# One ring of 19 slots of 1 MiB for all weights of a two-layer decoder with a mixture of experts

## The chip, the cores and the metric

The kernel runs on one core of a Trainium2 chip. The metric is the device time of one launch in microseconds. Everything is float32.

## The reference

Two layers, 256 tokens, width 1024. Each layer has a part with attention and a part with 32 experts, of which each token uses two.

```python
for l in range(DEPTH):                                   # DEPTH = 2
    h = rms_norm(x, norm1_g[l])
    proj = h @ w_in[l]                                   # 1024 x 3072
    o_da = diff_attention(...)                           # softmax attention, difference of two maps
    o_sb = stick_breaking_attention(...)
    x = x + jnp.concatenate([o_da, o_sb], axis=-1) @ w_out[l]      # 1024 x 1024
    h2 = rms_norm(x, norm2_g[l])
    x = x + hierarchical_moe(h2, ...)
...
# hierarchical_moe: top-1 group of 4, then top-2 experts of its 8; combine holds the two weights
hg = jnp.einsum('sd,edf->sef', hs, w_gate)               # 32 experts, 1024 x 256 each
hu = jnp.einsum('sd,edf->sef', hs, w_up)
act = jax.nn.silu(hg) * hu * combine.astype(hs.dtype)[..., None]
return jnp.einsum('sef,efd->sd', act, w_down)            # 32 experts, 256 x 1024 each
```

## The kernel before

The weights are far larger than on-chip memory, so they stream in: per layer six blocks of w_in and two of w_out (2 MiB each), then 96 expert matrices (gate, up, down) of 1 MiB each. The experts are worked through in 8 sets of 4. In a set each expert has 32 token slots, so the 4 experts fill 128 columns; a set with more than 32 tokens for one expert takes a second round, which reads the same weights again. The trace shows 18 rounds in the 16 sets of both layers: the seventh set (number 6) of each layer has the second round. TensorE does, for a set: gate and up, the gather of the next set's tokens, the transposition of the activations, down, and the scatter into x.

Before the change, gate and up live in six and a half places of 2 MiB, down in a buffer of its own of 4 MiB. Down of set g is loaded after down of set g-1 has been used, and behind it in the same queue stand most of gate and up of set g+1; the fourth gate of a set is loaded when gate and up of the set before it are done. The loops over sets are loops of the program, two sets to an iteration.

Of the kernel before, what the change touches and what calls it, by code (L numbers as in the profile page):

```python
# [24 lines left out]
ALU = mybir.AluOpType  # L25
ACT = mybir.ActivationFunctionType
AX = mybir.AxisListType

P = 128
D = 1024  # L30
# [24 lines left out]
BLOCKS = len(ORDER) + 2  # L55
SLOTS_W = 6
SIDE = SLOTS_W
SLOT = KC * HALF
UNITS = BLOCKS + EXPERTS


def block_slot(l, i):

    a, b = ((0, 1), (4, 5)) if l % 2 == 0 else ((4, 5), (0, 1))
    return (a + b + (2, 3) + a)[i]
# [6 lines left out]


def lane_slot(l, g, j):


    if j < 2:
        return block_slot(l, 2 + j - 2 * (g % 2))
    return SIDE if j == 2 and g % 2 else j


def up_at(l, g, j):


    return (SLOTS_W + 1) * SLOT if j == 3 and g % 2 else lane_slot(l, g, j) * SLOT + SLOT // 2


def last_down_at(l, j):


    return (2 if j < 2 else block_slot(l, 3)) * SLOT + (j % 2) * (SLOT // 2)

# [40 lines left out]
def decoder(nc, const, x, norm1_g, w_in, q_norm_g, k_norm_g, lambda_q1, lambda_k1, lambda_q2, lambda_k2,  # L133
            da_out_g, sb_out_g, w_out, norm2_g, w_router_group, b_router_group, w_router_expert,
            b_router_expert, w_gate, w_up, w_down, out):
    with ExitStack() as ctx:
# [6 lines left out]

        wbuf = sb("wbuf", [P, (SLOTS_W + 1) * SLOT + SLOT // 2])
        dnbuf = sb("dnbuf", [P, LANES, FC * D])
# [47 lines left out]
        def over(ap, n):  # L193
# [4 lines left out]
        stage = wbuf[:, SIDE * SLOT:SIDE * SLOT + SLOT // 2].rearrange("p (b t c) -> p b t c", b=2, t=TT)  # L198
        v_sb = wbuf[:, SIDE * SLOT + SLOT // 2:(SIDE + 1) * SLOT]\
            .rearrange("p (t v c) -> p t v c", t=TT, v=2)  # L200
        scratch = dnbuf[:, :, :].rearrange("p a b -> p (a b)")
# [29 lines left out]

        zeros_ready = sem("zeros_ready")
# [5 lines left out]
        block_in = [sem(f"block_in{i}") for i in range(BLOCKS)]  # L238
        block0_rest_in = sem("block0_rest_in")
        gu_in = [[sem(f"gu_in{p}{j}") for j in range(LANES)] for p in range(2)]  # L240
        dn_in = [sem(f"dn_in{j}") for j in range(LANES)]
        dn_last_in = [sem(f"dn_last_in{j}") for j in range(LANES)]
# [3 lines left out]
        proj_ps, proj_out, slot_used = sem("proj_ps"), sem("proj_out"), sem("slot_used")  # L246
# [18 lines left out]
        x_moe0 = sem("x_moe0")  # L265
# [36 lines left out]
        GATHERS = SETS + 1  # L302

        def second_round_early(eng, n_set, most, early):  # L310
            with eng.If(most > SLOTS):
                early(eng.snap(n_set * MORE + 1))

        def further_rounds(eng, n_set, most, late, whole, owed):
            base = eng.snap(n_set * MORE)
            with eng.If(most > SLOTS):
                late(eng.snap(base + 1))
                with eng.If(most > 2 * SLOTS):
                    with eng.Fori(2, ROUNDS) as r:
                        with eng.If(most > r * SLOTS):  # L320
                            whole(eng.snap(base + r), r)
                        with eng.Else():
                            eng.drain()
                            for s in owed:
                                eng.sem_inc(s, 1)
                with eng.Else():
                    eng.drain()
                    for s in owed:
                        eng.sem_inc(s, MORE - 1)
            with eng.Else():  # L330
                eng.drain()
                for s in owed:
                    eng.sem_inc(s, MORE)
# [5 lines left out]
        def _(sp_):  # L339
            def load_block(l, i):  # L340


                free = l * UNITS + (-LANES, -LANES, 0, 0, 0, 0, 1, 2)[i]
                if free > 0:
                    sp_.wait_ge(slot_used, free)
                if l > 0 and i in (1, 4):
                    sp_.wait_ge(dn_used, l * SETS)
                w, c = (w_in, ORDER[i] * HALF) if i < len(ORDER) else (w_out, (i - len(ORDER)) * HALF)
                dst = wbuf[:, block_slot(l, i) * SLOT:(block_slot(l, i) + 1) * SLOT].rearrange("p (k c) -> p k c", k=KC)

# [51 lines left out]
            for l in range(DEPTH):  # L402
                for i in range(BLOCKS):
                    if l == 0 or i > 0:
                        load_block(l, i)
# [40 lines left out]
        def _(act):  # L446
# [20 lines left out]
            def proj_tile(l, i, t):  # L467
                act.wait_ge(proj_ps, l * 12 + tile_number(i, t))
                if t == TT - 1:
                    act.sem_inc(slot_used, 1)  # L470
# [56 lines left out]
            def gate(s, n):  # L527
                act.wait_ge(s["gu_ps"], n)
                nc.scalar.activation(eg, ps[2][:, 0:FF], ACT.Exp, scale=-1.0).then_inc(s["gate_exp"], 1)  # L529
# [5 lines left out]
            def early(n):  # L535
                gather_copy(more, n, hgT_more)
                gate(more, n)

            def late(n):
                y_copy(more, n)  # L540

            def whole(n, r):
                early(n)
                late(n)

            for l in range(DEPTH):
# [60 lines left out]
                gather_copy(first, l * GATHERS + 1, hgT)  # L607
                act.wait_ge(routed, l + 1)
                with act.Fori(0, SETS) as g:
                    most = act.value_load(cnt[0:1, bass.ds(g, 1)], min_val=0, max_val=SEQ)  # L610
                    gate(first, act.snap(g + l * SETS + 1))
                    gather_copy(first, act.snap(g + l * GATHERS + 2), hgT)
                    second_round_early(act, g + l * SETS, most, early)
                    y_copy(first, act.snap(g + l * SETS + 1))
# [733 lines left out]
```

## Time and profile before

| what | value |
|---|---|
| time, median of 3 runs | 852.54 us (844.37 to 858.56) |
| profiled execution | 848.92 us, span 847.0 us |
| TensorE matmul busy | 691.3 us (82%) |
| VectorE, ScalarE busy | 311.1 us (37%), 123.9 us (15%) |
| read from HBM | 238.54 MB, 283 GB/s over the span |
| chain that ended last | PE 61%, issue 16%, PEldq 6%, DMA 5%, DVE 4% |
| granted TensorE clock | 0.938 of full speed |

The page cuts the span into 40 slices of 21.2 us and gives for each engine its busy share, and for the transfers the GB/s. The chain of waits follows the work that ended last back from the end; "issue" is time in which TensorE waited for nothing that the profile shows, and PEq and PEldq are its sequencer. SPq is the queue that issues all weight transfers.

### The profile page before, as it was taken

Reading aid. Unit: us, or ns where it says so; the run is one execution under the profiler, and the core shown is the slowest. Engines: PE = TensorE matmul, PEld = TensorE weight load, DVE = VectorE, ACT = ScalarE, POOL = GpSimd, SP = SyncE. Lnnn points to the kernel's source line nnn. Section 1 sums busy time; section 2 is a strip of 40 time slices with the busy share of each in tenths; the row PEclk is TensorE's granted clock in tenths of the full one; section 3 lists DMA queues with packets and bytes.
Section 4 is the critical chain, followed back from the end, with each engine's and each line's share of the span. In section 5 each row is a group of like instructions: output and inputs, shape, how many; then the busy total and the mean of one; then the engine's idle time right before and its main releaser. Section 6 shows DMA issues by size and latency. Waiting matters only on the chain.

```text
span 847.0 us, 10581 instructions
## 1 busy us (share of the span) xinstructions
PE 691.3 (82%) x3752; PEld 348.8 (41%) x3753; DVE 311.1 (37%) x692; ACT 123.9 (15%) x302; POOL 9.0 (1%) x19
## 2 busy tenths in 40 slices
PE   7998999888688478788799989998874684687885
PEld 4445465553333134242444545647331331333423
DVE  0437622442424133333424463425331331334333
ACT  3114521100000000010121444211000000000100
POOL 0000000010000000000100000000000000000000
PEclk9998999999989799899999989998997997999999
DMA  8893036739999999977496311492599999899531
GB/s 292 285 392 149 0 149 272 325 51 376 421 421 421 419 421 419 421 289 283 158 346 230 137 62 50 180 418 98 210 422 417 405 422 419 347 422 420 216 136 52
DMA packets 49808, 240.81 MB, mean 284 GB/s; under 512 B 7424, under 2 KB 7712, under 8 KB 25152
## 3 DMA queue, kind: packets, MB, share of 16 engines
q1 hardware_dynamic: 49120, 238.61, 70.5%
q0 software_dynamic: 608, 0.99, 1.0%
q8 instruction: 67, 1.10, 0.5%
q14 instruction: 13, 0.11, 0.0%
HBM read 238.54 MB, written 1.05 MB: 283 GB/s over the span
## 4 chain that ended last, share of the span: by engine, by line
PE 61%; issue 16%; PEldq 6%; DMA 5%; DVE 4%; PEld 4%; ACT 2%; DVEq 1%; ACTq 1%; SPq 0%
PE bank L1014 18%; PE bank L1159 14%; PE bank L1140 8%; PE bank L1112 7%; PE bank L1185 5%; DMA wbuf<-in_w_gate 4%; PEldq L1178 3%; PEldq L1323 1%; PEld bank L1159 1%; PE bank L1071 1%; PE bank L1058 1%; PEld bank L1176 1%; DMA wbuf<-in_w_in 1%; ACT qkT L533 1%; PE bank L1176 1%
## 5 line engine op out<-in xcount | busy, mean ns | idle before, releaser
L1159 PE MATMUL bank<-wbuf,qkT 128*32 128x512 f32 x1024 | 135.4, 687 | 71.7 <-issue 65.7
L1014 PE MATMUL bank<-wbuf,hTbuf 128*128 128x512 f32 x384 | 172.0, 605 | 2.0 <-DMA wbuf<-in_w_in 2.0
L1014 PEld LDWEIGHTS bank<-wbuf,hTbuf 128*128 128x128 f32 x384 | 73.3, 194 | 91.6 <-issue 89.3
L1159 PEld LDWEIGHTS bank<-wbuf,qkT 128*32 128x32 f32 x1024 | 42.2, 124 | 162.4 <-issue 159.1
L1140 PE MATMUL bank<-qkT,xn 128*128 128x128 f32 x576 | 72.1, 286 | 20.1 <-issue 20.1
L1140 PEld LDWEIGHTS bank<-qkT,xn 128*128 128x128 f32 x576 | 69.0, 200 | 34.7 <-issue 34.5
L787 DVE TENSOR_TENSOR x_sb<-x_sb,bank 128x512 f32<-128x512 f32 x72 | 46.3, 684 | 77.3 <-PE bank L1185 77.3
L1176 PE MATMUL bank<-dnbuf,qkT 128*32 128x512 f32 x512 | 63.1, 610 | 13.2 <-DVE qkT L776 7.1
L764 DVE TENSOR_SCALAR qkT<-qkT 128x256 f32<-128x256 f32 x18 | 5.3, 294 | 144.9 <-ACT qkT L529 144.9
L1112 PE MATMUL bank<-wbuf,hTbuf 128*128 128x512 f32 x128 | 56.0, 593 | 0.0
L529 ACT ACTIVATE qkT<-bank 128x256 f32<-128x256 f32 x18 | 6.9, 383 | 276.3 <-PEq L1162 276.3
L1185 PE MATMUL bank<-qkT,hTbuf 128*128 128x512 f32 x80 | 36.7, 601 | 8.5 <-ACT qkT L533 8.5
L1176 PEld LDWEIGHTS bank<-dnbuf,qkT 128*32 128x32 f32 x512 | 15.4, 110 | 52.6 <-issue 52.6
L1112 PEld LDWEIGHTS bank<-wbuf,hTbuf 128*128 128x128 f32 x128 | 23.9, 190 | 27.7 <-issue 27.7
L1185 PE MATMUL bank<-qkT 128*128 128x512 f32 x64 | 29.3, 600 | 5.3 <-ACT qkT L533 5.3
L766 DVE RECIPROCAL qkT<-qkT 128x256 f32<-128x256 f32 x18 | 31.6, 1753 | 1.4
L474 ACT ACTIVATE wbuf<-bank,rstd 128x512 f32<-128x512 f32 x24 | 16.4, 684 | 80.5 <-PE bank L1014 80.1
L1185 PEld LDWEIGHTS bank<-qkT,hTbuf 128*128 128x128 f32 x80 | 14.4, 189 | 31.6 <-issue 31.6
L525 ACT COPY qkT<-bank 128x512 f32<-128x512 f32 x18 | 10.5, 585 | 91.9 <-PE bank L1140 91.9
L533 ACT COPY qkT<-bank 128x512 f32<-128x512 f32 x18 | 10.5, 585 | 91.0 <-PEq L1178 91.0
L1185 PEld LDWEIGHTS bank<-qkT 128*128 128x128 f32 x64 | 11.5, 189 | 22.1 <-issue 22.1
L780 DVE COPY qkT<-bank 128x512 f32<-128x512 f32 x18 | 12.4, 690 | 21.9 <-PEq L1178 21.9
(187 smaller groups left out, 583.3 us busy)
## 6 DMA issues: line engine op xcount, KB each, us to landing
wbuf<-in_w_gate SPq DMA_DIRECT2D x64, 1024.0 KB, 13.6
wbuf<-in_w_up SPq DMA_DIRECT2D x64, 1024.0 KB, 19.2
dnbuf<-in_w_down SPq DMA_DIRECT2D x56, 1024.0 KB, 12.1
wbuf<-in_w_in SPq DMA_DIRECT2D x10, 2048.0 KB, 19.6
wbuf<-in_w_out SPq DMA_DIRECT2D x4, 2048.0 KB, 18.3
wbuf<-in_w_down SPq DMA_DIRECT2D x8, 1024.0 KB, 12.3
wbuf<-in_w_in SPq DMA_DIRECT2D x4, 1024.0 KB, 9.1
x_sb<-in_x SPq DMA_DIRECT2D x2, 512.0 KB, 4.7
```

Of the source, the lines that this page charges most:

```text
L474: nc.scalar.activation(dst, ps[PROJ_BANK[i][t]][:, :], ACT.Copy, scale=rstd[:, t:t + 1]).then_inc(proj_out, 1)
L533: nc.scalar.copy(y[:, HALF:], ps[5][:, :]).then_inc(s["y_a"], 1)
L766: V.reciprocal(rg, rg)
L780: V.tensor_copy(y[:, 0:HALF], ps[4][:, :]).then_inc(s["y_d"], 1)
L787: last = V.tensor_tensor(x_sb[:, t, c], x_sb[:, t, c], ps[SC_BANK[t][h]][:, :], ALU.add)
L1014: last = MM(ps[PROJ_BANK[i][t]][:, :], hT[:, k, t * P:(t + 1) * P], w[:, k, :], start=(k == 0), stop=(k == KC - 1))
L1112: last = MM(ps[OP_BANK[t][h]][:, :], hT[:, k, t * P:(t + 1) * P], w[:, k, :], start=(k == 0), stop=(k == KC - 1))
L1140: last = MM(ps[k // 4][:, (k % 4) * P:(k % 4 + 1) * P], xn[:, t, k * P:(k + 1) * P], sel[:, t, :], start=(t == 0), stop=(t == TT - 1))
L1159: MM(ps[2][j * SLOTS:(j + 1) * SLOTS, :].rearrange("p (a f) -> p a f", a=2), src[:, k, j * SLOTS:(j + 1) * SLOTS], halves[:, gate:up + 1:u ...
L1176: MM(ps[4 + h][j * SLOTS:(j + 1) * SLOTS, :], actT[:, c, j * SLOTS:(j + 1) * SLOTS], at[j][:, c * D + h * HALF:c * D + (h + 1) * HALF], st ...
L1178: pe.drain().then_inc(s[f"dn{h}_ps"], 1)
L1185: last = MM(ps[SC_BANK[t][h]][:, :], weights[:, t, :], y[:, h * HALF:(h + 1) * HALF], start=True, stop=True)
```

## The change

All weights go through 19 slots of 1 MiB, the same memory in total (15 slots' worth of one buffer and 4 of the other before). The blocks of w_in and w_out are loaded as two halves each. The 96 parts of a layer's experts go in the order set by set, gate, up, down; part n goes to the place of part n-19 and waits only for that one to be used. The first 19 parts of a layer wait for the block, or the attention scratch, that lay in their slot. The loops over sets are unrolled. In a set with a second round, the gather of the second round stands ahead of the first round's gate and up, the second gate and up follow it directly, into a bank of their own (3), and transposed weights and activations share banks 6 and 7 in halves. The gather of a ninth set, which no one used, is gone. VectorE copies the gathered tokens of the next set before the transposed activations. Matmul shapes and their number in a round stay as they were.

```diff
+SLOT = 2048
+PLAIN = 13
+SLOT_STAGE, SLOT_VALUES, SLOT_SCRATCH = 13, 14, 15
+SLOTS_W = 19
+PARTS = 3 * LANES
+GATE, UP, DOWN = range(3)
+GIVEN = [3, 4, 5, 6, 7, "stage", 8, 9, 10, 11, "values", "s16", "s17", "s18", "s15", 12, 13, 14, 15]
+SHARED = {"stage": SLOT_STAGE, "values": SLOT_VALUES, "s15": 15, "s16": 16, "s17": 17, "s18": 18}
+def plain(l, m):
+    return (m + 4 * l + 6) % PLAIN
+def block_slots(l, i):
+    return [plain(l, 2 * i + half) for half in range(2)]
+def expert_slot(l, n):
+    at = GIVEN[n % SLOTS_W]
+    return SHARED[at] if isinstance(at, str) else plain(l, at)
+def part(g, kind, j):
+    return g * PARTS + kind * LANES + j
+def last_part_in(m):
+    return next(n for n in reversed(range(SETS * PARTS)) if GIVEN[n % SLOTS_W] in (m + 4, m + 4 - PLAIN))
...
+        def wait_slot(eng, l, kind, n, half, at):
+            eng.wait_ge(slot_in[at], (arrived_before[l, kind, n, half] + 1) * 16)
...
+            def wait_part_used(l, n):
+                used = dn_used if n % PARTS // LANES == DOWN else gu_used
+                sp_.wait_ge(used, l * SETS + n // PARTS + 1)
             def load_block(l, i):
-                free = l * UNITS + (-LANES, -LANES, 0, 0, 0, 0, 1, 2)[i]
-                if free > 0:
-                    sp_.wait_ge(slot_used, free)
-                if l > 0 and i in (1, 4):
-                    sp_.wait_ge(dn_used, l * SETS)
-                w, c = (w_in, ORDER[i] * HALF) if i < len(ORDER) else (w_out, (i - len(ORDER)) * HALF)
-                dst = wbuf[:, block_slot(l, i) * SLOT:(block_slot(l, i) + 1) * SLOT].rearrange("p (k c) -> p k c", k=KC)
-                src = w[l, :, c:c + HALF].rearrange("(p k) c -> p k c" if i < len(ORDER) else "(k p) c -> p k c", p=P)
-                if i == 0:
-                    sp_.dma_start(dst[:, 0:KC // 2, :], src[:, 0:KC // 2, :]).then_inc(block_in[0], 16)
-                    sp_.dma_start(dst[:, KC // 2:, :], src[:, KC // 2:, :]).then_inc(block0_rest_in, 16)
+                w, c = (w_in, ORDER[i] * HALF) if i < IN_BLOCKS else (w_out, (i - IN_BLOCKS) * HALF)
+                src = w[l, :, c:c + HALF].rearrange("(p k) c -> p k c" if i < IN_BLOCKS else "(k p) c -> p k c", p=P)
+                for half in range(2):
+                    m = 2 * i + half
+                    if m >= PLAIN:
+                        sp_.wait_ge(proj_ps, l * 12 + tile_number((m - PLAIN) // 2, TT - 1))
+                    elif l > 0:
+                        wait_part_used(l - 1, last_part_in(m))
+                    at = block_slots(l, i)[half]
+                    sp_.dma_start(slot(at).rearrange("p (k c) -> p k c", c=HALF),
+                                  src[:, half * KC // 2:(half + 1) * KC // 2, :]).then_inc(slot_in[at], 16)
+            def wait_given(l, n):
+                at = GIVEN[n]
+                if at == "stage":
+                    sp_.wait_ge(qkT_ps, l * 8 + 8)
+                elif at == "s15":
+                    sp_.wait_ge(o_ss, (l + 1) * TT)
+                elif isinstance(at, str):
+                    sp_.wait_ge(o_ps, (l + 1) * TT)
+                elif at < 2 * IN_BLOCKS:
+                    sp_.wait_ge(proj_ps, l * 12 + tile_number(at // 2, TT - 1))
                 else:
-                    sp_.dma_start(dst, src).then_inc(block_in[i], 16)
-            def load_gate(l, g, parity, j):
-                at = lane_slot(l, parity, j) * SLOT
-                sp_.dma_start(wbuf[:, at:at + SLOT // 2], w_gate_e[g * LANES + (l * EXPERTS + j)]).then_inc(gu_in[parity][j], 16)
-            def load_up(l, g, parity, j):
-                at = up_at(l, parity, j)
-                sp_.dma_start(wbuf[:, at:at + SLOT // 2], w_up_e[g * LANES + (l * EXPERTS + j)]).then_inc(gu_in[parity][j], 16)
-            def load_gu(l, g, parity, j):
-                load_gate(l, g, parity, j)
-                load_up(l, g, parity, j)
-            LAST = SETS - 1
-            def load_rest(l, g, parity):
-                sp_.wait_ge(slot_used, g * LANES + (l * UNITS + BLOCKS))
-                load_gate(l, g, parity, 3)
-                if g is LAST:
-                    if l + 1 < DEPTH:
-                        load_block(l + 1, 0)
+                    sp_.wait_ge(oproj_ps, l * 4 + 3 + (at - 2 * IN_BLOCKS) // 2)
+            def load_part(l, n):
+                g, kind, j = n // PARTS, n % PARTS // LANES, n % LANES
+                if n < SLOTS_W:
+                    wait_given(l, n)
                 else:
-                    load_gu(l, g + 1, 1 - parity, 0)
-                if g is LAST:
-                    for j in range(LANES):
-                        at = last_down_at(l, j)
-                        sp_.dma_start(wbuf[:, at:at + SLOT // 2], w_down_e[LAST * LANES + l * EXPERTS + j])\
-                           .then_inc(dn_last_in[j], 16)
-                else:
-                    sp_.wait_ge(dn_used, g + l * SETS)
-                    for j in range(LANES):
-                        load_dn(l, g, j)
-                    load_gu(l, g + 1, 1 - parity, 1)
-                    load_gu(l, g + 1, 1 - parity, 2)
-                    load_up(l, g + 1, 1 - parity, 3)
-            def load_dn(l, g, j):
-                sp_.dma_start(dnbuf[:, j, :], w_down_e[g * LANES + (l * EXPERTS + j)]).then_inc(dn_in[j], 16)
+                    wait_part_used(l, n - SLOTS_W)
+                at = expert_slot(l, n)
+                sp_.dma_start(slot(at), (w_gate_e, w_up_e, w_down_e)[kind][l * EXPERTS + g * LANES + j])\
+                   .then_inc(slot_in[at], 16)
...
-                for j in range(LANES):
-                    sp_.wait_ge(slot_used, l * UNITS + 3 + j)
-                    load_gu(l, 0, 0, j)
-                sp_.wait_ge(o_ready, (l + 1) * TT)
-                for j in range(LANES):
-                    load_dn(l, 0, j)
-                load_gu(l, 1, 1, 2)
-                load_up(l, 1, 1, 3)
-                for j in range(2):
-                    sp_.wait_ge(slot_used, l * UNITS + BLOCKS - 1 + j)
-                    load_gu(l, 1, 1, j)
-                with sp_.Fori(0, SETS // 2 - 1) as h:
-                    load_rest(l, sp_.snap(h * 2 + 1), 1)
-                    load_rest(l, sp_.snap(h * 2 + 2), 0)
-                load_rest(l, LAST, 1)
+                for n in range(SETS * PARTS):
+                    load_part(l, n)
...
-            def expert_set(l, g, parity):
...
-                activate(first, n)
-                act_copy(first, n)
-                gather_copy(first, dve.snap(g + l * GATHERS + 2), hgT, selwT2[1 - parity], 6)
...
+            def expert_set(l, g, most):
...
                 with dve.If(most > SLOTS):
                     select(more, g, 1, sel_more, selw_more)
+                    gather_copy(more, m, hgT_more, selwT_more, more_half)
+                if g + 1 < SETS:
+                    dve.wait_ge(first["selwT_ps"], n)
+                    select(first, g + 1, None, sel, selw)
+                activate(first, n, FIRST_GU)
+                if g + 1 < SETS:
+                    gather_copy(first, n + 1, hgT, selwT2[(g + 1) % 2], first_half)
+                act_copy(first, n, first_half)
+                with dve.If(most > SLOTS):
+                    activate(more, m, MORE_GU)
                 y_copy(first, n)
                 into_x(first, n, x_moe)
+                further_rounds(dve, m, most, late, whole, DVE_MORE)
...
-            def expert_set(l, g, parity, last):
-                for j in range(LANES):
-                    pe.wait_ge(gu_in[parity][j], g * 16 + (l * SETS + 2 - parity) * 16)
-                gate_up(first, g + (l * GATHERS + 1), hgT, l, parity)
-                most = pe.value_load(cnt[0:1, bass.ds(g, 1)], min_val=0, max_val=SEQ)
-                n = pe.snap(g + l * SETS + 1)
-                with pe.If(most <= SLOTS):
-                    pe.sem_inc(slot_used, LANES)
-                following = pe.snap(g + l * GATHERS + 2)
-                gather(first, following)
-                pe.wait_ge(x_moe, g + (l * SETS + 1))
-                pe.wait_ge(x_more, g * MORE + (l * SETS * MORE + 1))
-                pe.wait_ge(first["selwT_out"], g + (l * GATHERS + 1))
-                transpose_weights(first, following, 6)
-                transpose_act(first, n)
-                def early(m):
-                    pe.wait_ge(first["hg_d"], g + (l * GATHERS + 2))
-                    pe.wait_ge(first["hg_a"], g + (l * GATHERS + 2))
-                    gather(more, m, sel_more)
-                    transpose_weights(more, m, 7, selw_more)
-                    gate_up(more, m, hgT_more, l, parity)
-                    pe.wait_ge(more["selwT_out"], m)
-                    with pe.If(most <= 2 * SLOTS):
-                        pe.sem_inc(slot_used, LANES)
+            def expert_set(l, g, most):
+                n = l * SETS + g + 1
+                m = (n - 1) * MORE + 1
                 def late(m):
-                    pe.wait_ge(more["actT_out"], m)
-                    pe.wait_ge(x_moe0, n)
-                    down(more, l, last)
-                    with pe.If(most <= 2 * SLOTS):
-                        pe.sem_inc(dn_used, 1)
-                    pe.wait_ge(x_moe, g + (l * SETS + 2))
+                    pe.wait_ge(x_moe, n + 1)
+                    transpose_act(more, m, more_half)
+                    down(more, m, l, g)
                     scatter(more, m, selwT_more)
...
+                with pe.If(most > SLOTS):
+                    pe.wait_ge(first["hg_d"], n)
+                    pe.wait_ge(first["hg_a"], n)
+                    pe.wait_ge(x_moe, n)
+                    pe.wait_ge(x_more, m)
+                    gather(more, m, sel_more)
+                    transpose_weights(more, m, more_half, selw_more)
+                gate_up(first, n, FIRST_GU, hgT, l, g)
+                with pe.If(most > SLOTS):
+                    gate_up(more, m, MORE_GU, hgT_more, l, g)
                     pe.wait_ge(more["selwT_out"], m)
-                    scatter(more, m, selwT_more)
-                second_round_early(pe, g + l * SETS, most, early)
-                for j in range(LANES):
-                    if last:
-                        pe.wait_ge(dn_last_in[j], (l + 1) * 16)
-                    else:
-                        pe.wait_ge(dn_in[j], g * 16 + (l * (SETS - 1) + 1) * 16)
-                pe.wait_ge(first["actT_out"], n)
-                down(first, l, last)
+                with pe.If(most <= 2 * SLOTS):
+                    pe.sem_inc(gu_used, 1)
+                if g + 1 < SETS:
+                    gather(first, n + 1)
+                    pe.wait_ge(x_moe, n)
+                    pe.wait_ge(x_more, m)
+                    pe.wait_ge(first["selwT_out"], n)
+                    transpose_weights(first, n + 1, first_half)
+                else:
+                    pe.wait_ge(x_moe, n)
+                    pe.wait_ge(x_more, m)
+                transpose_act(first, n, first_half)
+                down(first, n, l, g)
                 with pe.If(most <= SLOTS):
                     pe.sem_inc(dn_used, 1)
+                if g + 1 < SETS:
+                    pe.wait_ge(first["selwT_out"], n + 1)
+                scatter(first, n, selwT2[g % 2])
+                further_rounds(pe, m, most, late, whole, PE_MORE)
                 with pe.If(most > SLOTS):
-                    transpose_act(more, pe.snap(g * MORE + (l * SETS * MORE + 1)))
-                pe.wait_ge(first["selwT_out"], g + (l * GATHERS + 2))
-                scatter(first, n, selwT2[parity])
-                further_rounds(pe, g + l * SETS, most, late, whole, PE_MORE)
-                with pe.If(most > 2 * SLOTS):
-                    pe.sem_inc(slot_used, LANES)
+                    with pe.If(most > 2 * SLOTS):
+                        pe.sem_inc(gu_used, 1)
                     pe.sem_inc(dn_used, 1)
...
```

## Rows read from the trace of the kernel before

**Rows 1.** The page's 40 slices of the span, GB/s moved in each.

```profile
GB/s 292 285 392 149 0 149 272 325 51 376 421 421 421 419 421 419 421 289 283 158 346 230 137 62 50 180 418 98 210 422 417 405 422 419 347 422 420 216 136 52
```

**Rows 2.** Timeline of the transfer queue: start us, us, engine, line, operation, out<-in, count.

```profile
187.03 0.91 SPq L360 DMA_DIRECT2D wbuf<-in_w_gate  x2
...
600.05 0.91 SPq L360 DMA_DIRECT2D wbuf<-in_w_gate  x2
```

**Rows 3.** Chain of waits in the expert stages: start us, us, what.

```profile
347.54 9.96 PE bank L1159 x64
...
395.61 7.07 PE bank L1159 x64
...
644.32 5.99 PEldq L1323
...
765.57 4.79 issue
770.36 8.48 PE bank L1159 x64
```

More of the change, by code:

```diff
@@ L54, with arrivals @@
 ORDER = [DA_Q, DA_K, SB_Q, SB_K, DA_V, SB_V]
[L55 to L65, printed above, removed]
+IN_BLOCKS = len(ORDER)
+SLOT = 2048
[17 more added lines that the diff above has]
+    return next(n for n in reversed(range(SETS * PARTS)) if GIVEN[n % SLOTS_W] in (m + 4, m + 4 - PLAIN))
+def arrivals():
+    count, before = [0] * SLOTS_W, {}
+    for l in range(DEPTH):
+        names = [(l, "block", i, half, block_slots(l, i)[half]) for i in range(IN_BLOCKS + 2) for half in range(2)]
+        names += [(l, "expert", n, 0, expert_slot(l, n)) for n in range(SETS * PARTS)]
+        for l_, kind, n, half, slot in names:
+            before[l_, kind, n, half] = count[slot]
+            count[slot] += 1
+    return before
 def tile_number(i, t):
     return 2 * i + t + 1 if i < 4 else 2 * 4 + 2 * t + (i - 4) + 1
[L74 to L91, printed above, removed]
 SB_ORDER = [4, 5, 0, 1, 2, 3]
@@ L229, in decoder @@
         ps = [ctx.enter_context(nc.psum_tensor(f"bank{i}", [P, HALF], F32)) for i in range(8)]
+        first_half, more_half = slice(0, FF), slice(FF, 2 * FF)
+        SELW_BANK, ACT_BANK = 6, 7
+        FIRST_GU, MORE_GU = 2, 3
         zeros_ready = sem("zeros_ready")
@@ L237, in decoder @@
         par_in = [sem(f"par_in{l}") for l in range(DEPTH)]
[L238 to L242, printed above, removed]
+        slot_in = [sem(f"slot_in{n}") for n in range(SLOTS_W)]
         out_done = sem("out_done")
@@ L301, in decoder, with further_rounds @@
         MORE = ROUNDS - 1
-        GATHERS = SETS + 1
-        def second_round_early(eng, n_set, most, early):
+        arrived_before = arrivals()
+        def wait_slot(eng, l, kind, n, half, at):
+            eng.wait_ge(slot_in[at], (arrived_before[l, kind, n, half] + 1) * 16)
+        def further_rounds(eng, m, most, late, whole, owed):
             with eng.If(most > SLOTS):
[L312 to L317, printed above, removed]
+                late(m)
                 with eng.If(most > 2 * SLOTS):
@@ L329, in further_rounds @@
                         eng.sem_inc(s, MORE - 1)
+                eng.drain()
             with eng.Else():
@@ L402, in _ @@
             for l in range(DEPTH):
-                for i in range(BLOCKS):
-                    if l == 0 or i > 0:
-                        load_block(l, i)
+                for i in range(IN_BLOCKS + 2):
+                    load_block(l, i)
                     if l == 0 and i == 1:
@@ L533, in y_copy, with whole @@
                 nc.scalar.copy(y[:, HALF:], ps[5][:, :]).then_inc(s["y_a"], 1)
[L535 to L544, printed above, removed]
+            def whole(m, r):
+                gather_copy(more, m, hgT_more)
+                gate(more, m, MORE_GU)
+                y_copy(more, m)
+            def expert_set(l, g, most):
+                n = l * SETS + g + 1
+                m = (n - 1) * MORE + 1
+                with act.If(most > SLOTS):
+                    gather_copy(more, m, hgT_more)
+                gate(first, n, FIRST_GU)
+                with act.If(most > SLOTS):
+                    act.wait_ge(first["act_out"], n)
+                    gate(more, m, MORE_GU)
+                if g + 1 < SETS:
+                    gather_copy(first, n + 1, hgT)
+                y_copy(first, n)
+                further_rounds(act, m, most, lambda m: y_copy(more, m), whole, ACT_MORE)
             for l in range(DEPTH):
@@ L606, in _ @@
                 nc.scalar.activation(rs[:, 5, :], rs[:, 4, :], ACT.Exp).then_inc(rt_exp, 1)
-                gather_copy(first, l * GATHERS + 1, hgT)
+                gather_copy(first, l * SETS + 1, hgT)
                 act.wait_ge(routed, l + 1)
[L609 to L614, printed above, removed]
-                    further_rounds(act, g + l * SETS, most, late, whole, ACT_MORE)
+                for g in range(SETS):
+                    expert_set(l, g, act.value_load(cnt[0:1, g:g + 1], min_val=0, max_val=SEQ))
         @block.vector
@@ L786, in into_x @@
                         c = slice(h * HALF, (h + 1) * HALF)
-                        last = V.tensor_tensor(x_sb[:, t, c], x_sb[:, t, c], ps[SC_BANK[t][h]][:, :], ALU.add)
-                    if t == 0 and s is first:
-                        last.then_inc(x_moe0, 1)
+                        V.tensor_tensor(x_sb[:, t, c], x_sb[:, t, c], ps[SC_BANK[t][h]][:, :], ALU.add)
                 gap().then_inc(done, 1)
-            def expert_set(l, g, parity):
-                most = dve.value_load(cnt[0:1, bass.ds(g, 1)], min_val=0, max_val=SEQ)
-                dve.wait_ge(first["selwT_ps"], g + (l * GATHERS + 1))
-                select(first, g + 1, None, sel, selw)
-                with dve.If(most > SLOTS):
-                    select(more, g, 1, sel_more, selw_more)
-                n = dve.snap(g + l * SETS + 1)
-                activate(first, n)
-                act_copy(first, n)
-                gather_copy(first, dve.snap(g + l * GATHERS + 2), hgT, selwT2[1 - parity], 6)
-                def early(m):
-                    gather_copy(more, m, hgT_more, selwT_more, 7)
-                    activate(more, m)
+            def expert_set(l, g, most):
+                n = l * SETS + g + 1
+                m = (n - 1) * MORE + 1
                 def late(m):
+                    act_copy(more, m, more_half)
                     y_copy(more, m)
@@ L812, in whole @@
                     select(more, g, r, sel_more, selw_more)
[L813 to L814 removed]
+                    gather_copy(more, m, hgT_more, selwT_more, more_half)
+                    activate(more, m, MORE_GU)
                     late(m)
[L816 removed]
+                with dve.If(most > SLOTS):
+                    select(more, g, 1, sel_more, selw_more)
+                    gather_copy(more, m, hgT_more, selwT_more, more_half)
+                if g + 1 < SETS:
[5 more added lines that the diff above has]
+                act_copy(first, n, first_half)
+                with dve.If(most > SLOTS):
+                    activate(more, m, MORE_GU)
                 y_copy(first, n)
[L818 to L820 removed]
                 into_x(first, n, x_moe)
[L822 removed]
+                further_rounds(dve, m, most, late, whole, DVE_MORE)
             dve.sem_inc(x_moe, 1)
@@ L980, in _ @@
                 select_weights(first, [wgt[:, t, 0:LANES] for t in range(TT)], sel, selw)
-                gather_copy(first, l * GATHERS + 1, hgT, selwT2[0], 6)
-                with dve.Fori(0, SETS // 2) as pair:
-                    for parity in range(2):
-                        expert_set(l, dve.snap(pair * 2 + parity), parity)
+                gather_copy(first, l * SETS + 1, hgT, selwT2[0], first_half)
+                for g in range(SETS):
+                    expert_set(l, g, dve.value_load(cnt[0:1, g:g + 1], min_val=0, max_val=SEQ))
                 gap().then_inc(x_done, 1)
@@ L1107, in out_proj @@
                 pe.wait_ge(oT_a, l * TT + t + 1)
-                i = len(ORDER) + h
-                pe.wait_ge(block_in[i], (l + 1) * 16)
-                w = block_of(l, i)
+                i = IN_BLOCKS + h
+                for half in range(2):
+                    wait_slot(pe, l, "block", i, half, block_slots(l, i)[half])
                 for k in range(KC):
-                    last = MM(ps[OP_BANK[t][h]][:, :], hT[:, k, t * P:(t + 1) * P], w[:, k, :],
+                    last = MM(ps[OP_BANK[t][h]][:, :], hT[:, k, t * P:(t + 1) * P], block_rows(l, i, k),
                               start=(k == 0), stop=(k == KC - 1))
@@ L1153, in gate_up, with wait_parts @@
-            def gate_up(s, n, src, l, parity):
+            def wait_parts(l, g, kind):
+                for j in range(LANES):
+                    n = part(g, kind, j)
+                    wait_slot(pe, l, "expert", n, 0, expert_slot(l, n))
+            def gate_up(s, n, bank, src, l, g):
                 pe.wait_ge(s["hg_d"], n)
                 pe.wait_ge(s["hg_a"], n)
+                wait_parts(l, g, GATE)
+                wait_parts(l, g, UP)
+                halves = wbuf[:, :].rearrange("p (n k f) -> p n k f", k=KC, f=FF)
@@ L1156, in gate_up @@
                 for k in range(KC):
                     for j in range(LANES):
-                        gate, up = 2 * lane_slot(l, parity, j), up_at(l, parity, j) * 2 // SLOT
-                        MM(ps[2][j * SLOTS:(j + 1) * SLOTS, :].rearrange("p (a f) -> p a f", a=2),
-                           src[:, k, j * SLOTS:(j + 1) * SLOTS], halves[:, gate:up + 1:up - gate, k, :],
+                        gate, up = [expert_slot(l, part(g, kind, j)) for kind in (GATE, UP)]
+                        both = halves[:, gate:up + 1:up - gate, k, :] if up > gate else \
+                            halves[:, gate:(up - 1 if up else None):up - gate, k, :]
@@ L1161, in gate_up, with transpose_act @@
+                        MM(ps[bank][j * SLOTS:(j + 1) * SLOTS, :].rearrange("p (a f) -> p a f", a=2),
+                           src[:, k, j * SLOTS:(j + 1) * SLOTS], both,
                            start=(k == 0), stop=(k == KC - 1))
                 pe.drain().then_inc(s["gu_ps"], 1)
-            def transpose_act(s, n):
+            def transpose_act(s, n, half):
                 pe.wait_ge(s["act_out"], n)
                 for c in range(FC):
-                    last = TR(ps[3][:, c * P:(c + 1) * P], act_sb[:, c * P:(c + 1) * P], ident)
+                    last = TR(ps[ACT_BANK][:, half.start + c * P:half.start + (c + 1) * P], act_sb[:, c * P:(c + 1) * P], ident)
@@ L1168, in transpose_act, with down @@
                 last.then_inc(s["actT_ps"], 1)
-            def down(s, l, last):
-                at = [wbuf[:, last_down_at(l, j):last_down_at(l, j) + SLOT // 2] if last else dnbuf[:, j, :]
-                      for j in range(LANES)]
+            def down(s, n, l, g):
+                pe.wait_ge(s["actT_out"], n)
+                wait_parts(l, g, DOWN)
+                at = [slot(expert_slot(l, part(g, DOWN, j))) for j in range(LANES)]
                 for h in range(2):
@@ L1225, in whole @@
                     pe.wait_ge(x_more, m)
+                    if g + 1 < SETS:
+                        pe.wait_ge(first["hg_d"], n + 1)
+                        pe.wait_ge(first["hg_a"], n + 1)
                     gather(more, m, sel_more)
-                    transpose_weights(more, m, 7, selw_more)
-                    gate_up(more, m, hgT_more, l, parity)
-                    transpose_act(more, m)
-                    pe.wait_ge(more["actT_out"], m)
-                    down(more, l, last)
@@ L1317, in _ @@
                 keep_clock(4)
-                gather(first, l * GATHERS + 1)
-                transpose_weights(first, l * GATHERS + 1, 6)
+                gather(first, l * SETS + 1)
+                transpose_weights(first, l * SETS + 1, first_half)
                 pe.wait_ge(routed, l + 1)
-                with pe.Fori(0, SETS // 2 - 1) as pair:
-                    expert_set(l, pe.snap(pair * 2), 0, False)
-                    expert_set(l, pe.snap(pair * 2 + 1), 1, False)
-                with pe.Fori(SETS // 2 - 1, SETS // 2) as pair:
-                    expert_set(l, pe.snap(pair * 2), 0, False)
-                    expert_set(l, pe.snap(pair * 2 + 1), 1, True)
+                for g in range(SETS):
+                    expert_set(l, g, pe.value_load(cnt[0:1, g:g + 1], min_val=0, max_val=SEQ))
 NAMES = ["x", "norm1_g", "w_in", "q_norm_g", "k_norm_g", "lambda_q1", "lambda_k1", "lambda_q2", "lambda_k2",
```

82 lines of the change are left out of this document (39 added, 43 removed).

## Prediction

> In the expert stages the kernel is bound by weight transfer for most sets: from about 211 us on the queue moves 419 to 421 GB/s, slice after slice [rows 1]. A set has 12 parts of 1.05 MB, so it takes 12.58 MB / 421 GB/s = 29.9 us, one part 2.49 us. Only around the second round and in the last set does TensorE bind.
>
> Memory stays the same, and both kernels are 19 parts ahead when the first set's gate and up are done, at 187 and 600 us [rows 2]. What changes is order and holes. Set 6 needs 80 parts, 61 after those points, at least 152 us. So its gate and up could start at 339 us instead of 347.5, and at 752 instead of 770.4, where slices of 405, 347 and 417 GB/s and sequencer pauses of 5.99 and 4.79 us held it up [rows 1, 3]. That is 8 and 18 us. Set 6 with its second round lasts 48 us (347.5 to 395.6 [rows 3]); with the second gather ahead, while weights are awaited, and the two gate-and-ups together, I estimate 6 us less, in each layer. Attention and projections stay as they are. The sum is 8 + 18 + 12 = 38 us. I take off 6, because TensorE's own pace in layer 1 lies close to 29.9 us and the streams now skip three bodies a set.
>
> Strongest other way: if skipping those bodies in unrolled code costs a pause such as the 5.99 us at the loop [rows 3] in each of the 16 sets beyond what the transfers hide, 96 us come in against 38 saved, and the time is about 880 us, with a TensorE that feeds too late rather than weights that come late.
>
> I predict 820 us, range 798 to 846; faster by over 2% 0.70, within 2% 0.20, slower by over 2% 0.10.

## The result and the profile after

The kernel after takes 857.06 us (median of 26 runs, 849.96 to 862.61), the kernel before 851.76 us beside it (26 runs). The ratio is 1.0072, 95% interval 1.0047 to 1.0097: slower by about 5 us. The profiled execution of the kernel after took 866.6 us (span 864.8), longer than all 26 timed ones, so its stages are read for their kind more than for their last microsecond.

The page of the kernel after: the span, the transfers in 40 slices of 21.6 us, the queues, the chain.

```profile
span 864.8 us, 9938 instructions
...
GB/s 280 295 395 224 1 194 243 195 180 411 381 420 418 419 402 416 421 249 253 301 167 193 97 147 0 292 244 98 231 419 418 421 408 419 416 416 363 244 3 50
...
q1 hardware_dynamic: 49344, 238.61, 69.2%
...
q8 instruction: 67, 1.10, 0.5%
...
PE 63%; issue 16%; DVE 6%; PEldq 6%; ACT 2%; PEld 2%; DVEq 2%; DMA 1%; ACTq 1%; SPq 0%
```

The transfers look as before: about 420 GB/s in the expert stages [rows 1]. But DMA is 1% of the chain, where it was 5%. The chain of waits of the kernel after, first expert stage (start us, us, what), shows what stands there instead:

```profile
194.38 3.67 PE bank L1167 x8
198.05 9.20 issue
207.25 8.37 PE bank L1139 x64
...
226.53 3.67 PE bank L1167 x8
230.20 5.51 issue
235.72 9.49 PE bank L1139 x64
...
256.00 3.67 PE bank L1167 x8
259.68 5.85 issue
265.52 9.95 PE bank L1139 x64
...
286.29 3.67 PE bank L1167 x8
289.96 8.61 issue
298.57 8.79 PE bank L1139 x64
...
327.55 9.65 PE bank L1139 x64
```

L1167 is a set's scatter, L1139 the next set's gate and up. Ahead of each gate-and-up, TensorE pauses for 5.5 to 9.2 us with nothing that the profile names as a releaser. It isn't the weights: the last matrix that the gate-and-up at 235.72 needs is the fourth up, and this is its issue in the transfer queue:

```profile
L389 SPq DMA_DIRECT2D wbuf<-in_w_up x1: 328/328/328, 216.5 to 216.5; - x1
...
DMA to landing us min/median/max: 5.1/5.1/5.1
```

Issued at 216.5 us and landed 5.1 us later, it had been there for 14 us. For the gate-and-up at 207.25 the same part was issued at 184.3 and took 4.8 us, so it had waited 18 us.

From the gate-and-up at 207.25 us to the one at 327.55 us, four sets on, the pace is 30.1 us a set. That lies next to the 29.9 us that 12 parts need at 421 GB/s, which is why the queue looks full although TensorE doesn't wait for it.

Ahead of the gate-and-ups of sets 1 to 7 (in set 6 of the kernel after, ahead of the second gather, which stands first) the pauses add up to 43.4 us in layer 0 and 39.9 us in layer 1, 83.2 us together. Two of them, 4.85 us ahead of the second gather in each layer, are of another kind; this is the one of layer 0, in the timeline of TensorE:

```profile
356.43 5.44 PE L1113 MATMUL bank<-hTbuf,xn 128*128 128x128 f32 x32 [4.85 <-DVEq L715]
```

L715 is VectorE's selection of the tokens of the second round. VectorE does it after it has added the scatter of the set before into x, and TensorE waits for it. The other twelve, 73.5 us, have no releaser. In the kernel before the same sum is 30.8 + 39.7 = 70.5 us, with two waits for weights in it, both in layer 0 (ahead of sets 4 and 6); in layer 1 its weights too were there in time.

The gate-and-ups after a pause are also slow. Stretches of the kernel after (us, then PE, PEld, DVE, ACT, POOL busy, granted clock, DMA share, GB/s):

```profile
207.25:215.60 8.35, 8.35 (x64) 2.32 (x64) 0.00 (x0) 0.00 (x0) 0.00 (x0) 0.84 1.01 418
...
235.72:245.20 9.48, 9.48 (x64) 2.52 (x64) 0.00 (x0) 0.00 (x0) 0.00 (x0) 0.74 1.00 414
...
362.00:369.00 7.00, 7.00 (x65) 1.98 (x64) 2.20 (x10) 0.48 (x1) 0.00 (x0) 1.00 1.01 422
```

The same 64 matmuls take 7.0 us where TensorE was busy just before, and 8.4 and 9.5 us after pauses, at a mean granted clock of 0.84 and 0.74. The kernel before shows it too: 8.48 us after a pause of 4.79 us [rows 3].

### The profile page after: what moved, and what is told of

Read it like the earlier page. It is cut to its first block, busy times and chain, and to the rows that moved or that the text cites. A ratio compares the mean times of both kernels' runs of the same rounds, so it can differ in the third digit from the quotient of the medians.

```text
span 864.8 us, 9938 instructions
## 1 busy us (share of the span) xinstructions
PE 694.4 (80%) x3684; PEld 340.2 (39%) x3684; DVE 304.0 (35%) x671; ACT 122.6 (14%) x299; POOL 9.0 (1%) x19
## 3 DMA queue, kind: packets, MB, share of 16 engines
HBM read 238.54 MB, written 1.05 MB: 277 GB/s over the span
## 4 chain that ended last, share of the span: by engine, by line
PE 63%; issue 16%; DVE 6%; PEldq 6%; ACT 2%; PEld 2%; DVEq 2%; DMA 1%; ACTq 1%; SPq 0%
PE bank L987 18%; PE bank L1139 16%; PE bank L1113 8%; PE bank L1167 7%; PE bank L1085 6%; PEldq L1159 5%; ACT qkT L510 1%; PE bank L1044 1%; PE bank L1031 1%; PEld bank L1157 1%; DVE qkT L738 1%; DMA wbuf<-in_w_in 1%; PE bank L1064 1%; PE bank L1007 1%; DVE qkT L756 1%
## 5 line engine op out<-in xcount | busy, mean ns | idle before, releaser
L1139 PE MATMUL bank<-wbuf,qkT 128*32 128x512 f32 x1024 | 139.6, 707 | 74.7 <-issue 73.6
L1139 PEld LDWEIGHTS bank<-wbuf,qkT 128*32 128x32 f32 x1024 | 39.4, 127 | 171.1 <-issue 169.5
L1157 PE MATMUL bank<-wbuf,qkT 128*32 128x512 f32 x576 | 75.7, 646 | 18.2 <-DVE qkT L756 16.2
L1113 PE MATMUL bank<-qkT,xn 128*128 128x128 f32 x512 | 62.4, 281 | 10.6 <-issue 10.6
L1113 PEld LDWEIGHTS bank<-qkT,xn 128*128 128x128 f32 x512 | 60.0, 196 | 23.0 <-issue 22.9
L1167 PE MATMUL bank<-qkT,hTbuf 128*128 128x512 f32 x80 | 36.7, 601 | 8.2 <-ACT qkT L510 8.2
L1157 PEld LDWEIGHTS bank<-wbuf,qkT 128*32 128x32 f32 x576 | 15.9, 114 | 66.1 <-issue 45.4
L1167 PE MATMUL bank<-qkT 128*128 128x512 f32 x64 | 29.4, 601 | 6.5 <-ACT qkT L510 6.5
L1167 PEld LDWEIGHTS bank<-qkT,hTbuf 128*128 128x128 f32 x80 | 14.4, 189 | 31.3 <-issue 31.3
L510 ACT COPY qkT<-bank 128x512 f32<-128x512 f32 x18 | 10.5, 585 | 112.1 <-PEq L1159 112.1
L760 DVE COPY qkT<-bank 128x512 f32<-128x512 f32 x18 | 12.4, 691 | 38.4 <-PEq L1159 38.4
L738 DVE COPY qkT<-bank 128x512 f32<-128x512 f32 x16 | 11.1, 692 | 32.4 <-PE bank L1113 32.4
L1167 PEld LDWEIGHTS bank<-qkT 128*128 128x128 f32 x64 | 11.5, 189 | 25.0 <-issue 25.0
```

The costliest lines, as they stand in the source:

```text
L510: nc.scalar.copy(y[:, HALF:], ps[5][:, :]).then_inc(s["y_a"], 1)
L738: V.tensor_copy(dst[:, 0:4, :], ps[0][:, :].rearrange("p (k s) -> p k s", k=4)).then_inc(s["hg_d"], 1)
L1113: last = MM(ps[k // 4][:, (k % 4) * P:(k % 4 + 1) * P], xn[:, t, k * P:(k + 1) * P], sel[:, t, :], start=(t == 0), stop=(t == TT - 1))
L1139: MM(ps[bank][j * SLOTS:(j + 1) * SLOTS, :].rearrange("p (a f) -> p a f", a=2), src[:, k, j * SLOTS:(j + 1) * SLOTS], both, start=(k == 0) ...
L1157: MM(ps[4 + h][j * SLOTS:(j + 1) * SLOTS, :], actT[:, c, j * SLOTS:(j + 1) * SLOTS], at[j][:, c * D + h * HALF:c * D + (h + 1) * HALF], st ...
L1167: last = MM(ps[SC_BANK[t][h]][:, :], weights[:, t, :], y[:, h * HALF:(h + 1) * HALF], start=True, stop=True)
```

## Experiments

The time in each experiment is a median; the ratio is to the kernel before measured beside it, so it doesn't follow exactly from the times of two different experiments. A body is the code of a round that stands in the program whether it is run or not.

Theory 1: TensorE waits for its own code. At the end of a set it jumps over bodies that are not run (the second round, and the loop for a third and further rounds). Rival 2: the transfers or their order set the time. Rival 3: the new order of the second round costs what the ring gains.

### The ring without skips

```diff
-                with pe.If(most > SLOTS):
+                if most > SLOTS:
...
-                    expert_set(l, g, pe.value_load(cnt[0:1, g:g + 1], min_val=0, max_val=SEQ))
+                    expert_set(l, g, 2 * SLOTS if g == 6 else SLOTS)
```

The same on VectorE and ScalarE. With the choices made when the program is written, the bodies for a third and further rounds and the reading of the token count go too.

> The kernel after, with the choice between one and two rounds made when the program is written (set 6 of each layer has two rounds, all others one), so no engine jumps over an unused body; the bodies for a third and further round are left out of the code. Theory 1 (TensorE waits for its own code after jumping over bodies that are not run: 3.6 to 9.2 us ahead of each gate-and-up in the kernel after): these pauses fall to about 2 us or to a wait for weights, and the time falls to 815 to 828 us. Rival 2 (the ring's order of transfers, or the transfers' pace, sets the time): within 1% of 857 us. Rival 3 (the new order of the second round and of VectorE's copies costs what the ring gains): 845 to 857 us, with the extra time in set 6.

Measured: 812.81 us, ratio to before 0.9575 (0.9503 to 0.9647), 2 us below what theory 1 had. Its transfers and its gate-and-ups (page; timeline of TensorE with start us, us, idle time before and releaser):

```profile
GB/s 299 233 387 355 0 104 362 185 34 390 420 420 421 421 420 421 420 419 406 373 182 204 105 155 1 201 266 208 78 423 421 421 420 420 422 420 420 420 130 52
```

```profile
248.35 9.68 PE L1139 MATMUL bank<-wbuf,qkT 128*32 128x512 f32 x64 [6.73 <-DMA wbuf<-in_w_up]
278.17 8.43 PE L1139 MATMUL bank<-wbuf,qkT 128*32 128x512 f32 x64 [6.13 <-DMA wbuf<-in_w_up]
307.98 8.89 PE L1139 MATMUL bank<-wbuf,qkT 128*32 128x512 f32 x64 [7.42 <-DMA wbuf<-in_w_up]
340.32 7.07 PE L1139 MATMUL bank<-wbuf,qkT 128*32 128x512 f32 x64
```

The first two pauses (ahead of sets 1 and 2) are 1.74 us each, and from set 3 on TensorE waits for weights: the sets stand 29.8 us apart, the pace of 12 parts at 421 GB/s. From set 0 to set 5 it takes 132.9 us in each layer, the kernel after 151.1 and 148.3: without the pauses TensorE uses up the parts that have been loaded ahead, and only then do weights bind. Rivals 2 and 3 fall as what holds the kernel after at 857 us. The wait for VectorE's selection ahead of the second gather is still there, so the bodies aren't what makes it:

```profile
334.74 5.44 PE L1113 MATMUL bank<-hTbuf,xn 128*128 128x128 f32 x32 [3.92 <-DVEq L715]
```

### The old places, unrolled

```diff
-                with pe.Fori(0, SETS // 2 - 1) as pair:
-                    expert_set(l, pe.snap(pair * 2), 0, False)
-                    expert_set(l, pe.snap(pair * 2 + 1), 1, False)
...
+                for g in range(SETS):
+                    expert_set(l, g, g % 2, g == SETS - 1)
```

> The kernel before, with the loops over the sets on TensorE, VectorE and ScalarE unrolled and nothing else changed; the transfer queue keeps its loop, all bodies stay in the code. Theory 1: the pauses of 11 us at the loop's turn go, and each boundary has one of 4 to 9 us from the jump over the bodies instead; the time stays between 848 and 860 us. Rival 2: 850 to 854 us, and gate-and-up waits for weights as often as before. If unrolling alone is a gain, under 840 us.

Measured: 840.85 us, ratio 0.9913 (0.9867 to 0.9960). Faster than theory 1 and rival 2 had it, and just above the 840 us named for a gain by unrolling. Two of its gate-and-ups:

```profile
230.17 8.53 PE L1158 MATMUL bank<-wbuf,qkT 128*32 128x512 f32 x64 [4.52 <-issue]
...
290.44 8.77 PE L1158 MATMUL bank<-wbuf,qkT 128*32 128x512 f32 x64 [4.36 <-issue]
```

The pauses of 11 us at the loop's turn are gone, as expected, and those that took their place are 2 to 5 us in all but one (7.3 us), not 4 to 9: their sum is 57.0 us against 70.5. Two of them, 4.60 and 7.26 us in layer 0, are waits for weights. So unrolling alone is a gain of about 10 us by the medians, 7 us (3 to 11) by the ratio, and the change, which unrolls too, had it in hand.

### The old places, without skips

The edits of the two runs above together, on the kernel before.

> The kernel before, unrolled as in the run beside it, and with the choice between one and two rounds made when the program is written; bodies for further rounds are left out of the code. Old places and old order of transfers. Theory 1: 825 to 838 us, with gate-and-up now waiting for weights in most sets; what the ring itself is worth is the distance to the ring without skips, 5 to 15 us. Rival 2: within 1% of 852 us. Rival 3: well below the ring without skips, by 10 us or more.

Measured: 820.12 us, ratio 0.9659 (0.9591 to 0.9726), 5 us faster than theory 1 had. Its gate-and-ups:

```profile
255.51 9.97 PE L1158 MATMUL bank<-wbuf,qkT 128*32 128x512 f32 x64 [5.05 <-DMA wbuf<-in_w_gate]
285.35 8.71 PE L1158 MATMUL bank<-wbuf,qkT 128*32 128x512 f32 x64 [6.33 <-DMA wbuf<-in_w_gate]
315.19 9.14 PE L1158 MATMUL bank<-wbuf,qkT 128*32 128x512 f32 x64 [6.61 <-DMA wbuf<-in_w_gate]
```

The old places keep the pace of 29.8 us just as well. From set 0 to set 5 they need 134.8 us (180.38 to 315.19) and 134.9 in layer 1, the ring 132.9 (175.07 to 307.98) in both: the ring is 1.9 and 2.0 us ahead. From set 5 to set 7, which takes in the second gather in either order, it is 73.9 us (307.98 to 381.90) against 75.6 (315.19 to 390.81), and 73.8 against 75.9 in layer 1: 1.7 and 2.1 us. By the medians the ring's own worth is 820.1 - 812.8 = 7.3 us.

### The ring without the body for a third round

```diff
-                with eng.If(most > 2 * SLOTS):
-                    with eng.Fori(2, ROUNDS) as r:
-                        with eng.If(most > r * SLOTS):
-                            whole(eng.snap(m - 1 + r), r)
...
```

The function is shared, so the body goes on TensorE, VectorE and ScalarE.

> The kernel after with all its run-time choices for a second round, but without the body for a third and further rounds (a case that these inputs do not have; it is left out of the code), so that the jump at the end of a set goes over some 90 TensorE instructions instead of some 380. Theory 1, if the length of the jump matters: the pauses ahead of gate-and-up fall by half or more and the time to 825 to 845 us. Theory 1, if any jump costs the same: 853 to 860 us. Rivals 2 and 3: 853 to 860 us.

Measured: 831.17 us, ratio 0.9782 (0.9709 to 0.9854), 26 us below the kernel after. No computation of the kernel after is taken away, only code that is jumped over. Its gate-and-ups and its code fetches:

```profile
201.15 7.20 PE L1130 MATMUL bank<-wbuf,qkT 128*32 128x512 f32 x64 [3.03 <-issue]
225.93 8.77 PE L1130 MATMUL bank<-wbuf,qkT 128*32 128x512 f32 x64 [3.00 <-issue]
252.30 7.07 PE L1130 MATMUL bank<-wbuf,qkT 128*32 128x512 f32 x64 [3.02 <-issue]
```

```profile
q8 instruction: 48, 0.79, 0.4%
```

The pauses fall from 9.20, 5.51 and 5.85 us to 3.0 us each, and after these three TensorE waits for weights (6.78 and 7.03 us ahead of sets 4 and 5). The fetches on q8 fall from 67 to 48.

### The ring with the two jumps apart

```diff
+                gate_up(first, n, FIRST_GU, hgT, l, g)
                 with pe.If(most > SLOTS):
-                    pe.wait_ge(first["hg_d"], n)
-                    pe.wait_ge(first["hg_a"], n)
                     pe.wait_ge(x_moe, n)
                     pe.wait_ge(x_more, m)
                     gather(more, m, sel_more)
                     transpose_weights(more, m, more_half, selw_more)
-                gate_up(first, n, FIRST_GU, hgT, l, g)
-                with pe.If(most > SLOTS):
                     gate_up(more, m, MORE_GU, hgT_more, l, g)
```

> The kernel after, with TensorE's gather of the second round moved back from ahead of the first gate-and-up to just behind it, in one body with the second gate-and-up; everything is computed. The question is why the ring with all its bodies (857.1 us) is 16 us slower than the old places unrolled with all theirs (840.9 us), when without bodies it is 7 us faster. Theory 1a (two jumps in a row at the end of a set, over the last bodies and then at once over the second gather, each with its own wait for code): the pauses of 5.4 to 9.2 us ahead of gate-and-up fall to the 2 to 4.6 us that the old places show, and the time falls to 832 to 845 us. Theory 1b (the length of the code alone counts): no change, 853 to 860 us. Rival (order of the second round in set 6): only set 6 changes, by under 5 us in each layer.

Measured: 853.02 us, ratio 1.0030 (0.9990 to 1.0070). One of its gate-and-ups:

```profile
233.75 9.75 PE L1139 MATMUL bank<-wbuf,qkT 128*32 128x512 f32 x64 [5.11 <-issue]
```

The pauses are 5.1 to 5.4 us in sets 1 to 5 of layer 0 and 5.1 to 8.3 in layer 1, their sum 72 us against 83. That is some 4 us by the medians, and the two intervals overlap. The 16 us between the ring and the unrolled old places, both with all their bodies, are not explained by two jumps in a row (theory 1a, which had 832 to 845 us): about a quarter is in it by the medians, and none is possible too. The pauses stay near 5 us and the time at the lower end of theory 1b, by which the length of the code alone counts.

### No skips on TensorE alone

The edit of the first run, on TensorE's program alone.

> The kernel after, with the choice between one and two rounds made when the program is written on TensorE alone (its bodies for a third and further round are left out of the code); VectorE and ScalarE keep all their bodies and jumps. Theory 1 (it is TensorE's own code that is waited for): 812 to 822 us, close to the ring without any skips (812.8 us). If the jumps of VectorE and ScalarE matter as much: 830 to 850 us.

Measured: 823.80 us, ratio 0.9664 (0.9611 to 0.9718), just outside what theory 1 had. By the medians TensorE's own skips are 33 of the 44 us between the ring with and without skips; VectorE's and ScalarE's are the other 11. By the ratios the 11 are 8, and the two intervals overlap a little. The traces bear the 11 out: from set 0 to set 7 this kernel takes 211.9 us in layer 0 and 212.1 in layer 1, the ring without skips 206.8 and 206.7. The page's queue of code packets:

```profile
q8 instruction: 30, 0.49, 0.2%
```

It has 67 packets of 16 KB in the kernels before and after and in the unrolled old places, and 30 here, where only TensorE's program was changed: q8 is TensorE's code, and 37 of its fetches belong to the bodies and the jumps.

## Why the prediction was wrong

The forecast was 820 us, a gain of 32 us, by a ring of 19 slots that keeps the weights coming without holes. Measured were 857.1 us against 851.8, a ratio of 1.0072 (1.0047 to 1.0097).

**The main cause.** In the kernel after, TensorE's pace in the expert stages is set by waits for its own code and not by weights. At the end of each set it jumps over the bodies, the code for second and further rounds, which 14 of the 16 sets don't run, and then stands still for 3.6 to 9.2 us. In sets 1 to 6 of layer 0 the weights have by then been there long: 12 to 18 us when gate and up begin. All pauses ahead of gate and up are 83.2 us in the kernel after (9.7 of them a wait for VectorE) and 70.5 us in the kernel before (two of them in part waits for weights). Removing only the body for a third round, which is never run with these inputs, on all three engines took the time from 857.1 to 831.2 us. Settling all choices between one and two rounds when the program is written, so that nothing is jumped over (in what follows: the ring without skips), took it to 812.8 us, and doing that on TensorE alone to 823.8 us. The kernel before with its loops unrolled and the same choices settled (in what follows: the old places without skips) took 820.1 us. The change left the bodies in and so got none of this.

The 83.2 us of pauses are worth only 44 us, because weights bind once the pauses are gone. With them a set takes 30.1 us in layer 0 of the kernel after, as it happens close to the 29.9 us that its transfers need, so the parts loaded ahead are never used up. Without them the first two sets take 22.8 us each, and from set 3 on TensorE waits for weights at 29.8 us a set.

**"What changes is order and holes", 8 and 18 us from the pace.** This step failed, and it was most of the sum. I took the stretches at 420 GB/s as proof that transfers bind, and expected the ring's order to bring set 6 forward by 8 us in layer 0 and 18 us in layer 1. The stretches show only that the queue is hardly ever empty: both kernels run 19 parts ahead, and in the ring a part is requested as soon as one is used, so the transfers keep pace with TensorE whoever of the two leads. What tells them apart is whether the part that a gate-and-up needs has just landed or lain there for long. The order alone is worth little: without skips, set 5 starts 132.9 us after set 0 with the ring and 134.8 us (134.9 in layer 1) with the old places, both at 29.8 us a set once weights bind. So where the sum had 8 and 18 us, the runs show 1.9 and 2.0. The holes in the transfers of the kernel before were mostly made by TensorE's pauses, and those stayed. In the kernel after, set 6 began its gate-and-up 185.5 us after set 0, with 10.4 us of this for the second gather and the wait ahead of it; in the kernel before 169.1.

**The bound itself was right.** 12 parts of 1.05 MB at 421 GB/s are 29.9 us. Without skips the ring's sets 3, 4 and 5 start at 248.35, 278.17 and 307.98 us, 29.8 us apart, and each waits for an up matrix that just landed. The forecast of 820 us with gate-and-up of set 6 at 339 us fits that kernel, which takes 812.8 us and has set 6 at 340.3; but this is partly luck, since most of its gain comes from the bodies and the ring adds only 7.3 us to it.

**6 us a layer from the second round's new order.** Right in sign where nothing is jumped over, but far too large: from set 5 to set 7 the ring takes 73.9 us against 75.6 with the old places in layer 0, and 73.8 against 75.9 in layer 1, so 1.7 and 2.1 us. With the bodies in, it isn't there: from the scatter of set 5 to the gate-and-up of set 7 the kernel after takes 55.8 us in layer 0, the kernel before 52.9. The second gather was meant to fill a wait for weights, but it has a wait of its own that the sum left out: TensorE stands for VectorE's selection of the tokens of the second round, 4.85 us in the kernel after, with the weights long there, and still 3.92 us in the ring without any skips.

**6 us taken off for the skips.** The mechanism was named and priced far too low, since I held that the transfers would hide it: the jumps cost 44 us by the runs with and without them. Transfers hide a pause only where they are late, and here they weren't. The way to the other side that I gave, 5.99 us in each of 16 sets and 880 us in all, has the mechanism and the size of a pause (5.5 to 9.2 us in the first five) but adds it on top of a kernel that has 70.5 us of pauses already; and its own terms, 852 + 96 - 38, make 910 us and not 880. It was right to name it and wrong to give it little weight: the unexplained 4.79 us at 765.57 us and 5.99 us at 644.32 us in the chain of the kernel before were most likely it at work, for the weights of the sets that followed had landed 7 and 13 us before those sets began, and with the loops unrolled the pause of 11.0 us in which the 5.99 us stand was 2.3 us.

**The lower clock.** A pause costs a second time. In the kernel after, the gate-and-up behind it runs at a mean granted clock of 0.70 to 0.84 and takes 8.4 to 10.0 us in place of 7.07, so up to 3 us a set.

**What stays open.** With all bodies in, the ring is 16 us slower than the kernel before with its loops unrolled (857.1 against 840.9 us; 14 by the ratios), though it is 7 us faster without them. Their pauses are 83.2 and 57.0 us, with the same 67 fetches of TensorE's code. So why the change made the kernel slower than before by 5 us, and not only no faster, is not shown in full. Putting the second gather back behind the first gate-and-up, so that no two jumps follow each other there, gave 853.0 us, some 4 of the 16. The rest may hang on where the targets of the jumps lie in the code; that was not tried. That the pauses are waits for code is read from what taking code out did to them and to the fetches; no row of a trace names code as a releaser.

Why the code is late, the Trainium skill states in "Runtime: NRT & Kernel Launch", section "Instruction fetch mechanics": code is fetched in blocks of 16 KiB, 256 instructions, strictly in sequence, and a taken branch to a target outside the window of two blocks stops the engine until the block has come. These runs agree with it: the body for a third round is about 280 TensorE instructions by the counts of its parts in the trace, and its removal cut the fetches from 67 to 48 and the first three pauses of each layer from between 5.4 and 9.2 us down to 3.0. The 280 is an estimate. The same section says that kernels prefer full unrolling. Unrolling the kernel before agrees with that by 7 to 10 us; the ring shows that unrolling is not enough as long as each copy carries bodies that are jumped over.

## What to carry to other kernels

A queue at full rate isn't proof that transfers bind when loads are requested as slots come free and the engine's own pace happens to be close to theirs; look at when the part that an engine is about to use landed. Ahead of a change to prefetching, find what ends the waits before the first instruction of a stage: a pause marked only as issue, with its data there, can be code behind a jump, as here, and then no buffer helps it. When an operation is moved forward to fill a wait, check that what it needs is there by then. Keep rare bodies short, or out of the line that each iteration walks, and settle at writing time what can be settled.

## What the runs showed of the hardware

- Code that never runs costs time: 26 us of 857 for one body per set, on three engines, that is always jumped over. TensorE's pause between a set's scatter and the next gate-and-up is 5.4 to 9.2 us with it in sets 1 to 5, 3.0 us with a shorter jump, and 1.7 us straight on, where no weights are waited for.
- The number of code fetches doesn't tell the price: 67 fetches of TensorE's code went with 57.0, 70.5, 72 and 83.2 us of pauses in four kernels.
- Pauses of 5 us and more were followed by matmuls at a mean granted clock of 0.70 to 0.84 in the kernel after; after the pauses of 1.74 us in the ring without skips the 64 matmuls took the full-clock 7.07 us. In between it went either way: after 3.0 us they took 7.20, 8.77 and 7.07 us, after 1.99 us in the kernel before 8.98.
- Skips on VectorE and ScalarE, which are busy 35% and 14% of the span, cost 11 us: by the difference between 823.8 and 812.8 us, and by 5.0 and 5.4 us more from set 0 to set 7 in the two layers; no run took them out alone.
